# Two heads' half-row products in alternation: stick-breaking logits by block, indexer heads in pairs on two banks

### Which function is being tuned?

```python
# indexer: 4 heads of 64, one shared key; each query keeps its best keys
s_idx = einsum('bqhd,bsd->bqhs', qi, ki) * 64 ** -0.5
score = einsum('bqhs,bqh->bqs', relu(s_idx), wi)          # then causal mask
_, sel = top_k(score, topk)                               # then softmax attention over sel
# stick-breaking: 6 heads of 64, strictly causal
z = einsum('bqhd,bshd->bhqs', q, k) * 64 ** -0.5
log_rem = where(strict, log_sigmoid(-z), 0)
log_a = where(strict, z + cumsum(log_rem, reverse=True), -inf)
out = einsum('bhqs,bshd->bqhd', exp(log_a), v)
```

### Which lines change?

The indexer makes two heads at a time, one on each half of the rows, into banks 7 and 0; the second product of the first pair waits for the last projection copy, since bank 0 held that. The stick-breaking logits of two heads alternate block by block, and both heads' waits stand ahead of the first product.

```diff
@@ -349,6 +349,7 @@
         TURN_BANK = [2, 3, 5]
 
         F_BANK = [1, 3, 5, 6, 6, 6, 6, 6]
+        I_BANK = [7, 0]
 
         def act_at(of, f):
             return of[:, bass.ds(f, 1), :].rearrange("p o n -> p (o n)")
@@ -877,7 +878,7 @@
                         act.wait_ge(i_mm, at(i_mm, n + 1))
                         if n >= 2:
                             act.wait_ge(i_sc, at(i_sc, n - 1))
-                        act.activation(relu_s[:, n % 2, 0:P * (t + 1)], ps[:, 7, 0:P * (t + 1)], ACT.Relu,
+                        act.activation(relu_s[:, n % 2, 0:P * (t + 1)], ps[:, I_BANK[e % 2], 0:P * (t + 1)], ACT.Relu,
                                        scale=0.125).then_inc(i_relu, 1)
 
 
@@ -1679,13 +1680,18 @@
 
                 def index(t, e):
 
-                    if (t, e) == (1, 0):
-                        pe.wait_ge(t_ev, at(t_ev, 10))
-                    else:
-                        pe.wait_ge(i_relu, at(i_relu, 4 * (t - 1) + e))
-                    rows = slice(HD * (e % 2), HD * (e % 2) + HD)
-                    pe.matmul(ps[:, 7, 0:P * (t + 1)], featT[rows, F_QI + e // 2, P * t:P * t + P], featT[rows, F_KI, 0:P * (t + 1)],
-                              start=True, stop=True).then_inc(i_mm, 1)
+                    n = 4 * (t - 1) + e
+                    for i in range(2):
+                        if n + i == 0:
+                            pe.wait_ge(t_ev, at(t_ev, 10))
+                        elif n + i == 1:
+                            pe.wait_ge(p_ev, at(p_ev, 15))
+                        else:
+                            pe.wait_ge(i_relu, at(i_relu, n + i - 1))
+                    for i in range(2):
+                        rows = slice(HD * i, HD * i + HD)
+                        pe.matmul(ps[:, I_BANK[i], 0:P * (t + 1)], featT[rows, F_QI + e // 2, P * t:P * t + P], featT[rows, F_KI, 0:P * (t + 1)],
+                                  start=True, stop=True).then_inc(i_mm, 1)
 
                 for c in range(3):
                     w = CHUNK[c][1] - CHUNK[c][0]
@@ -1756,25 +1762,26 @@
                         feature(t - 1, half, 0, 4)
                         index(t, 2 * half)
                         feature(t - 1, half, 4, KD)
-                        index(t, 2 * half + 1)
-
-
-                def logits(h):
-
-                    rows = slice(HD * (h % 2), HD * (h % 2) + HD)
-                    pe.wait_ge(f_ev, at(f_ev, (2, 3, 4, 4, 6, 6)[h]))
-                    if h == 0:
+
+
+                def logits(q):
+
+                    pe.wait_ge(f_ev, at(f_ev, 2 * q + 2 if q else 3))
+                    if q == 0:
                         pe.wait_ge(p_ev, at(p_ev, 15))
-                    elif h >= 2:
-                        pe.wait_ge(b_exp, at(b_exp, h - 1))
-                    if h >= 3 and h % 2:
-                        pe.wait_ge(b_cp, at(b_cp, h // 2))
+                        pe.wait_ge(i_relu, at(i_relu, 12))
+                    else:
+                        pe.wait_ge(b_exp, at(b_exp, 2 * q))
+                        pe.wait_ge(b_cp, at(b_cp, q))
                     for i in range(4):
-                        pe.matmul(bz(h, i), featT[rows, F_KB + h // 2, P * i:P * i + P], featT[rows, F_QB + h // 2, P * i:TP],
-                                  start=i != 3, stop=False, skip_group_check=True)
-                    for i in range(4):
-                        mm = pe.matmul(bz(h, i, 0, P), id_bf, bb_bf, start=False, stop=True, skip_group_check=True)
-                    mm.then_inc(b_z, 1)
+                        for n in range(2):
+                            rows = slice(HD * n, HD * n + HD)
+                            pe.matmul(bz(n, i), featT[rows, F_KB + q, P * i:P * i + P], featT[rows, F_QB + q, P * i:TP],
+                                      start=i != 3, stop=False, skip_group_check=True)
+                    for n in range(2):
+                        for i in range(4):
+                            mm = pe.matmul(bz(n, i, 0, P), id_bf, bb_bf, start=False, stop=True, skip_group_check=True)
+                        mm.then_inc(b_z, 1)
 
                 def remainders(h):
 
@@ -1806,8 +1813,7 @@
                     mm.then_inc(bk_tr, 1)
 
                 for q in range(3):
-                    logits(2 * q)
-                    logits(2 * q + 1)
+                    logits(q)
                     feature(2 * q + 3, 0)
                     feature(2 * q + 3, 1)
                     remainders(2 * q)
```

### Where does the old version spend its time?

How to read it: one execution, slowest core, us unless ns; L and a number is a source line. 1 busy time by engine, 2 the same in 40 slices (tenths; PEclk the granted TensorE clock), 3 DMA queues, 4 the chain that set the end, 5 groups by cost and what they waited for, 6 DMA issues and landing times.

```text
span 1720.5 us, 31176 instructions
## 1 busy us (share of the span) xinstructions
PE 1637.9 (95%) x12030; PEld 1487.6 (86%) x12032; DVE 885.7 (51%) x1567; ACT 681.6 (40%) x981; POOL 271.3 (16%) x448
## 2 busy tenths in 40 slices
PE   5999979999999999998999999799999999999898
PEld 4787836799999999997978786369999999999898
DVE  5657884144555553322748488632355555522325
ACT  3344544235444442224443344532444444322241
POOL 2320240021111111000104105101111111100000
PEclk9999989699999999998999999888999999999989
DMA  5133142132223232332322311322232322233321
GB/s 163 51 95 81 32 134 74 30 86 74 85 85 98 79 89 80 89 92 75 86 75 79 103 48 55 94 66 69 72 89 85 94 85 85 80 92 89 98 61 57
DMA packets 225670, 140.07 MB, mean 81 GB/s; under 512 B 13074, under 2 KB 219684, under 8 KB 225504
## 3 DMA queue, kind: packets, MB, share of 16 engines
q1 hardware_dynamic: 223172, 133.32, 26.9%
q0 software_dynamic: 2400, 5.42, 1.0%
HBM read 131.06 MB, written 7.65 MB: 81 GB/s over the span
## 4 chain that ended last, share of the span: by engine, by line
PE 83%; DVE 10%; ACT 2%; issue 2%; DMA 1%; POOL 0%; DVEq 0%; SPq 0%; POOLq 0%; ACTq 0%
PE ps L1624 24%; PE ps L1626 23%; PE ps L1625 23%; DVE score L1285 2%; DVE m L1282 2%; PE ps L1930 1%; PE ps L2005 1%; PE ps L1687 1%; DVE w_L L1184 1%; PE ps L1773 1%; PE ps L1917 1%; PE ps L1873 1%; PE ps L1927 1%; DVE stat L1403 1%; PE ps L1651 1%
## 5 line engine op out<-in xcount | busy, mean ns | idle before, releaser
L1184 DVE TENSOR_TENSOR w_L<-w_raw,w_H 128x1024 fp32r<-128x1024 f32 (+4 forms) x236 | 257.3, 1099 | 443.7 <-ACT w_H L822 443.7
L1624 PE MATMUL ps<-bH,w_H 128*128 128x272 f32 x1664 | 481.9, 290 | 1.4 <-ACT projT L822 1.4
L1626 PE MATMUL ps<-bH,w_L 128*128 128x272 f32 x1664 | 480.2, 289 | 0.0
L1625 PE MATMUL ps<-bL,w_H 128*128 128x272 f32 x1664 | 478.5, 288 | 0.0
L822 ACT ACTIVATE w_H<-w_raw 128x1024 fp32r<-128x1024 f32 (+4 forms) x236 | 220.0, 943 | 298.6 <-PE ps L1626 298.3
L1624 PEld LDWEIGHTS ps<-bH,w_H 128*128 128x128 f32 x1664 | 313.5, 188 | 2.3 <-ACT projT L822 1.9
L1625 PEld LDWEIGHTS ps<-bL,w_H 128*128 128x128 f32 x1664 | 314.5, 189 | 0.2
L1626 PEld LDWEIGHTS ps<-bH,w_L 128*128 128x128 f32 x1664 | 313.4, 188 | 0.0
L1624 PE MATMUL ps<-actH,w_H 128*128 128x272 f32 x704 | 204.1, 290 | 0.0
L1626 PE MATMUL ps<-actH,w_L 128*128 128x272 f32 x704 | 203.7, 289 | 0.0
L1625 PE MATMUL ps<-actL,w_H 128*128 128x272 f32 x704 | 202.7, 288 | 0.0
(11 more groups left out here) (318 smaller groups left out, 2427.2 us busy)
## 6 DMA issues: line engine op xcount, KB each, us to landing
w_raw<-in_w_up SPq DMA_DIRECT2D x88, 512.0 KB, 3.8
w_raw<-in_w_down SPq DMA_DIRECT2D x32, 512.0 KB, 3.6
w_raw<-in_w_in SPq DMA_DIRECT2D x24, 512.0 KB, 4.9
w_raw<-in_w_ple_gate SPq DMA_DIRECT2D x16, 512.0 KB, 3.7
w_raw<-in_w_down SPq DMA_DIRECT2D x16, 384.0 KB, 3.2
w_raw<-in_w_out SPq DMA_DIRECT2D x16, 320.0 KB, 3.4
w_raw<-in_w_in SPq DMA_DIRECT2D x8, 452.0 KB, 3.5
w_raw<-in_w_in SPq DMA_DIRECT2D x8, 384.0 KB, 3.2
```

Of the source, the lines that this page charges most:

```text
L1184: ins = dve.tensor_tensor(w_L[u % SPLIT][:, a:b], w_raw[raw_slot(l, u)][:, a:b], w_H[u % SPLIT][:, a:b].bitcast(F32), ALU.subtract)
L1624: pe.matmul(out, wh, xh, start=start, stop=False)
L1625: pe.matmul(out, wh, xl, start=False, stop=False)
L1626: return pe.matmul(out, wl, xh, start=False, stop=stop)
```

### How long did it take before?

| what | value |
|---|---|
| median of three runs | 1719.51 us (1717.09 to 1720.02) |
| profiled execution | 1722.34 us, span 1720.5 us |
| PE busy | 1637.9 us, 95% |
| DVE busy | 885.7 us, 51% |
| ACT busy | 681.6 us, 40% |
| chain that ended last | PE 83%, DVE 10%, ACT 2%, issue 2%, DMA 1% |
| indexer products (L1687) | 48 records, median 535 ns |
| stick-breaking logits (L1773) | 96 records, median 429 ns |

### Faster or slower?

| | before | after |
|---|---|---|
| median of 20 runs | 1719.13 us | 1716.90 us |
| lowest to highest | 1717.09 to 1723.65 us | 1712.39 to 1719.02 us |
| profiled execution (span) | 1722.34 us (1720.5 us) | 1719.02 us (1717.2 us) |

What follows compares the result with a forecast made beforehand. TensorE was taken to bind through the indexer phase, then VectorE's top-k. Top-k starting 4.3 us earlier plus about 0.7 us from the logits gave 5 us per layer, 10 us for two: 1710 us, range 1703 to 1717 us.

Steps and rivals of the forecast that it cites:

- the term for the first pair's wait: First indexer pair: needs bank 0, so waits for the last projection copy; 1.9 us of waiting.
- the sum: Per layer: VectorE's top-k starts some 4.3 us earlier, plus about 0.7 us from the logits; 5 us.
- six returns to the dense products: Indexer phase: six switches back to the dense products fall away; about 1.2 us less per layer.
- VectorE's trailing work: End of the indexer: VectorE's last score and next weight split no longer trail the last product; about 1.0 us.
- half-row products run side by side: Indexer and logits: two half-row products overlap, so six indexer pairs cost six single products; 5.0 us less per layer.
- the logits' saving: Logits: TensorE saves 2.4 us a pair, 7.1 us a layer; about 0.7 us counted, since VectorE is busy with top-k.
- the wait for the eviction ahead of the first logits: Ahead of the first logits pair: TensorE waits on the eviction, 0.9 us off the logits' saving.

### Why was the forecast wrong?

The forecast was a gain of 10 us, 5 us in each layer; the median fell by 2.2 us.

**Main cause: a wait that was priced at its own length only.** The second product of the first indexer pair needs a PSUM bank that the last projection copy leaves late. The forecast said 1.9 us for this (its two rows give 1.84 us), and the trace shows 1.99 us. What it left out is the clock behind the wait: TensorE's granted clock was 0.60 and 0.63 for the next 4.1 us in the two layers, and dense products came 0.23 us apart instead of 0.12 us. That is 1.6 us more in each layer. With the second product of that pair in a bank that comes free earlier, wait and clock loss both vanish: the stage from the first feature product to the attention logits, 115.0 us before and 111.9 us with the change as made, falls to 108.3 us, and the kernel takes 1704.6 us, 12.3 us less than with the change as made. In the profiled executions this stage gives 7.1 us in the two layers and the attention stage, below, 4.3 us. With the wait kept but filled with 16 unused products in each layer, only the clock loss vanishes: 110.3 us for the stage and 1710.2 us for the kernel, 6.7 us less than with the change as made; in the profiled executions this stage gives 3.1 us and the attention stage 4.1 us. So 2.0 of the 3.6 us a layer are the wait and 1.6 us the clock.

**The step that failed** is therefore the term for the first pair's wait: 1.9 us a layer should have been 1.99 us of idle time plus 1.6 us of slow products. In the profiled executions the span fell by 3.3 us, 6.7 us less than forecast: the slow products are 3.1 us of that, the attention stage (second cause) is 2.1 us, and 1.5 us are spread over what is left.

**With the clock held, the rest of the sum was close.** The filled kernel has the wait and no clock loss, which is what the sum described: it is 4.7 and 4.3 us shorter than before in that stage, against 5 us forecast, and 1710.2 us in all against 1710 us. That the total agrees owes something to chance, since the attention stage of its first layer was 1.8 us shorter as well, which no term had. Without the wait the sum was 6.9 us a layer, and the kernel with the earlier bank, which has no wait there, was 6.7 and 6.3 us shorter in that stage. Two terms of the sum, 1.2 us for six returns to the dense products and 1.0 us for VectorE's trailing work, were measured by no run alone.

**Second cause: the attention stage was taken as unchanged.** The forecast had no term for it: that is the stage from the second set of attention logits to the last value product of the decode tokens. It was 0.1 us longer in the first layer and 2.0 us longer in the second. One place in it shows a different clock, although its instructions are the same in all kernels. These rows are the stretches from 38 to 48 us after the second set of attention logits, from the kernel before, first and second layer:

```profile
263.90:273.90 10.00, 7.11 (x40) 3.65 (x40) 1.51 (x4) 5.41 (x13) 0.00 (x0) 0.83 0.00 0
1106.40:1116.40 10.00, 7.11 (x53) 4.01 (x51) 2.85 (x6) 6.32 (x15) 0.00 (x0) 1.00 0.05 11
```

from the kernel after:

```profile
261.10:271.10 10.00, 7.10 (x40) 3.66 (x40) 1.51 (x4) 5.51 (x13) 0.00 (x0) 0.83 0.00 0
1100.60:1110.60 10.00, 7.10 (x40) 3.66 (x40) 1.51 (x4) 5.43 (x13) 0.00 (x0) 0.83 0.01 2
```

and from the kernel with the earlier bank:

```profile
258.30:268.30 10.00, 7.11 (x51) 3.87 (x49) 2.98 (x7) 6.32 (x14) 0.00 (x0) 1.00 0.08 19
1090.20:1100.20 10.00, 7.11 (x53) 4.02 (x51) 2.66 (x6) 6.32 (x15) 0.00 (x0) 1.00 0.04 9
```

TensorE is busy for 7.1 us of every such stretch. Where the clock stayed at 1.00 it got through 51 to 53 records in them, and at 0.83 only 40. The kernel after the change has the low clock in both layers, the kernel before in one, the kernels with the earlier bank, with the filled wait and with the indexer pairs alone in none; there the whole stage takes 100.4 to 100.7 us instead of 102.5 and 102.6 us. This is a gain lost in a stage that the change does not touch. The low clock goes together with the clock from 16 to 24 us of the stage, which was 0.78 to 0.81 in these three places and 0.87 to 0.98 in the eight places where none followed. In the twelfth, the second layer of the kernel with the alternating logits alone, it was 0.71, and the clock was low earlier (0.84 from 24 to 38 us) and the stage 103.4 us long. What tips it is open: no run held everything else and moved only the start of the stage. It is not the wait at the first pair alone, since the kernel with only the indexer pairs has that wait in both layers and the full clock in both of these stretches. The same program differs from execution to execution as well: the 20 runs of the changed kernel go from 1712.4 us at a mean granted clock of 0.959 to 1719.0 us at 0.954.

**Right: half-row products run side by side.** A pair of indexer products costs as much as a single one (1.13 us for a pair of 512 columns, 1.12 us for one alone), and a pair of logits as much as one head (2.43 against 2.42 us). The Trainium skill, page "TensorEngine Tiling (Array Packing)", section "Key Properties", says that different tiles of the array can load weights and multiply in parallel; this trace agrees, by 16 records of logits in 2.43 us.

**Right, but not in size: the logits' saving is mostly off the path.** The forecast gave about 0.7 us a layer to it, because VectorE's top-k binds behind the indexer phase. With the alternating logits alone the stage was 0.6 and 0.3 us shorter, and the kernel took 1719.7 us against 1719.0 us of the kernel before beside it, a ratio of 0.9996 (0.9987 to 1.0006). TensorE waits for VectorE's clamp instead, 1.52 us ahead of the first remainders. Beside the indexer pairs the alternation is worth more: with the wait and the clock loss in both kernels the stage was 111.9 us with it and 113.4 us without it, and with the wait (in one of them filled) and the full clock in both 110.3 and 111.6 us. That makes about 1.3 to 1.5 us of some 7 us that it saves TensorE, not 0.7 us. By difference the pairs without their wait then gave some 5.0 to 5.4 us a layer (6.7 and 6.3 us less 1.3 us), where the forecast had 6.2 us, so the sum agrees partly because two misses cancel. The forecast's shares of the chain gave no order: before the change the chain stayed on TensorE, with the logits on it, until about 175 us, and with TensorE relieved VectorE takes it over at 148 us.

**Right: the wait for the eviction ahead of the first logits.** Forecast 0.9 us, in the trace 0.82 us. Behind this shorter wait the clock stayed up: the granted clock was 1.00 from 140.24 to 144.30 us.

### What carries over to other kernels?

When an edit puts a wait into a stretch where TensorE runs without a break, price the wait, and as a risk also the products behind it at the lower clock; here 2.0 us of idle time cost 3.6 us in both layers of the changed kernel. Look for the resource that comes free earliest, here another bank for one product, before taking the one that makes the code regular; and where a wait cannot go, unused products in it can pay, here 1.6 us a layer for 16 of them. Before counting a saving on a busy engine, ask which engine binds next: the shorter logits alone stood behind VectorE and gave no gain that could be told. Where a stage that the edit does not touch changes its length from trace to trace, compare the stage that was edited, and not the total alone.

### What did the runs show of the hardware that was not expected?

- At the first pair the clock did not fall while TensorE waited, but after it had work again. The stretch of the 1.99 us wait has a granted clock of 1.00, the pair behind it still takes 0.70 us as at full clock, and the dense products after that pair come 0.23 us apart.
- The same wait of 1.99 us before the same instructions was followed by a granted clock of 0.60, 0.63 and 0.68 over the next 4.1 us in three places and of 1.00 in a fourth. A single trace does not show whether a wait will cost its clock. The Trainium skill, page "TensorE: Matmul & The Clock Gate", section "What's actually happening", calls the throttled state the default that activity releases; the filled wait agrees, with 1.00 in both layers where the empty wait had 0.60 and 0.63.
- Adding 32 products of no use made the kernel 6.7 us faster than without them. In the profiled executions 3.1 us of the gain lie behind the wait that they filled; 4.1 us lie in the attention stage, where what tips the clock is open.
